# First norm of each layer: the spread weight row read from PSUM, means on VectorE, turns by half tile, filler products

**Profile.** One profiled execution on the slowest core, in us unless ns is written; L12 is line 12 of the kernel. 1 busy time (PEld: TensorE's weight loads), 2 busy tenths in 40 slices (PEclk: granted clock), 3 DMA queues, 4 the chain that ended last, 5 costly groups with the idle time before them and its releaser, 6 DMA issues.

```text
span 1379.3 us, 19995 instructions
## 1 busy us (share of the span) xinstructions
PE 1343.1 (97%) x6992; PEld 1054.8 (76%) x6992; DVE 924.2 (67%) x2021; ACT 597.7 (43%) x1248; POOL 787.7 (57%) x599
## 2 busy tenths in 40 slices
PE   7999999999999999999889999999999999999997
PEld 5888877777777877778577888777777778777784
DVE  4587866646684357999547787665566842599983
ACT  4423334343433145777453432433334321477771
POOL 4566644454445665768655576455444457557783
PEclk9999999999999999999889999999999999999999
DMA  5436422223221579999632242222222127699994
GB/s 156 132 100 174 123 73 85 61 80 105 79 74 62 192 283 344 365 372 363 137 124 77 61 137 78 79 78 73 78 95 91 62 77 270 238 381 370 362 341 101
DMA packets 115067, 225.35 MB, mean 163 GB/s; under 512 B 18667, under 2 KB 28325, under 8 KB 114959
## 3 DMA queue, kind: packets, MB, share of 16 engines
q1 hardware_dynamic: 102526, 198.64, 42.5%
q0 software_dynamic: 9936, 16.81, 5.3%
q10 hardware_dynamic: 2496, 8.52, 1.6%
HBM read 216.52 MB, written 31.25 MB: 180 GB/s over the span
## 4 chain that ended last, share of the span: by engine, by line
PE 88%; DVE 6%; ACT 2%; issue 2%; POOL 1%; DMA 1%; POOLq 0%; SPq 0%; ACTq 0%; DVEq 0%
PE bank L996 23%; PE bank L998 22%; PE bank L997 22%; PE bank L1192 4%; PE bank L1313 3%; PE bank L1204 3%; PE bank L1225 3%; PE bank L1273 2%; PE bank L1215 1%; PE bank L1146 1%; DVE probs L2065 1%; POOL w_lo L847 1%; PE bank L1021 1%; PE bank L1283 1%; PE bank L1332 1%
## 5 line engine op out<-in xcount | busy, mean ns | idle before, releaser
L841 POOL TENSOR_SCALAR w_hi<-raw 128x1024 fp32r<-128x1024 f32 (+2 forms) x142 | 149.1, 1050 | 408.9 <-PE bank L998 405.7
L847 POOL TENSOR_TENSOR w_lo<-raw,w_hi 128x512 fp32r<-128x512 f32 (+2 forms) x288 | 359.3, 1268 | 16.4 <-ACT w_hi L1776 4.6
L997 PE MATMUL bank<-w_hi,hT_lo 128*128 128x512 f32 (+2 forms) x696 | 259.1, 372 | 0.0
L996 PE MATMUL bank<-w_lo,hT_hi 128*128 128x512 f32 (+2 forms) x576 | 216.0, 375 | 1.8 <-DVE hT_lo L1880 1.0
L998 PE MATMUL bank<-w_hi,hT_hi 128*128 128x512 f32 (+2 forms) x576 | 212.2, 368 | 0.0
L996 PE MATMUL bank<-hT_lo,w_hi 128*128 128x512 f32 x384 | 159.5, 415 | 0.0
L998 PE MATMUL bank<-hT_hi,w_hi 128*128 128x512 f32 x384 | 150.8, 393 | 0.0
L997 PE MATMUL bank<-hT_hi,w_lo 128*128 128x512 f32 x384 | 150.1, 391 | 0.0
L997 PEld LDWEIGHTS bank<-w_hi,hT_lo 128*128 128x128 f32 x696 | 131.7, 189 | 20.4
L996 PEld LDWEIGHTS bank<-w_lo,hT_hi 128*128 128x128 f32 x576 | 108.9, 189 | 21.1 <-issue 1.9
L998 PEld LDWEIGHTS bank<-w_hi,hT_hi 128*128 128x128 f32 x576 | 108.9, 189 | 17.9
(11 more groups left out here) (367 smaller groups left out, 2910.5 us busy)
## 6 DMA issues: line engine op xcount, KB each, us to landing
raw<-in_w_gate SPq DMA_DIRECT2D x48, 512.0 KB, 3.8
work<-in_w_ff_gate SPq DMA_DIRECT2D x46, 512.0 KB, 6.6
work<-in_w_ff_up SPq DMA_DIRECT2D x46, 512.0 KB, 9.0
work<-in_w_ff_down SPq DMA_DIRECT2D x23, 1024.0 KB, 9.7
raw<-in_w_in SPq DMA_DIRECT2D x40, 512.0 KB, 3.6
raw<-in_w_branch SPq DMA_DIRECT2D x24, 512.0 KB, 3.7
w_lo_raw<-in_w_ff_down SPq DMA_DIRECT2D x10, 1024.0 KB, 9.6
X<-in_w_ff_gate SPq DMA_DIRECT2D x20, 512.0 KB, 5.9
```

Source lines behind the costliest of these rows:

```text
L841: nc.gpsimd.tensor_scalar(w_hi[:, two, :, 0:w], raw[:, slot, :, 0:w], 1.0, 0.0, ALU.mult, ALU.add).then_inc(split_hi, 1)
L847: last = nc.gpsimd.tensor_tensor(w_lo[:, two, kk, 0:w], raw[:, slot, kk, 0:w], w_hi[:, two, kk, 0:w].bitcast(F32), ALU.subtract)
L996: nc.tensor.matmul(out_ap, s_hi, m_lo, start=start, stop=False)
L997: nc.tensor.matmul(out_ap, s_lo, m_hi, start=False, stop=False)
```

**Starting point.**

- median of 3 runs: 1382.76 us
- profiled execution: 1381.07 us, span 1379.3 us
- PE busy: 1343.1 us, 97% of the span
- DVE busy: 924.2 us, 67%
- ACT busy: 597.7 us, 43%
- POOL busy: 787.7 us, 57%
- chain that ended last: PE 88%, DVE 6%, ACT 2%, issue 2%

**Task.**

```python
def rms_norm(x, g):
    xf = x.astype(jnp.float32)
    y = xf * lax.rsqrt(jnp.mean(xf * xf, axis=-1, keepdims=True) + EPS)
    return (y * g.astype(jnp.float32)).astype(x.dtype)

for l in range(DEPTH):                      # DEPTH = 2
    h = rms_norm(x, norm_mix_g[l])          # 512 x 1024
    x = x + hybrid_mixer(h, ...)            # begins with proj = h @ w_in
    h = rms_norm(x, norm_ffn_g[l])
    x = x + hier_moe(h, ...)
```

**Patch.** The spread row goes to banks G[2] and G[3] and stays there; VectorE reads it from PSUM. The mean moves from ScalarE to VectorE, each just ahead of its scaling, and the third scaling comes ahead of the first low-half subtraction, the fourth ahead of the second. A turn waits for each half tile by itself. TensorE runs products whose results nobody uses: 7 before and 3 after the spread in layer 0, 16 and 14 in layer 1, where the spread now also waits until the expert rows are all added (its banks were in use until then). The turn of the parameter rows moves behind the last tile's turn.

```diff
-                    nc.tensor.matmul(G[a][:, :], one, mix_gain[0:1, a * 512:(a + 1) * 512], start=True,
+                    nc.tensor.matmul(G[2 + a][:, :], one, mix_gain[0:1, a * 512:(a + 1) * 512], start=True,
                                      stop=True).then_inc(gain_spread, 1)
+            def warm_ones(n):
+                for _ in range(n):
+                    nc.tensor.matmul(G[0][:, 0:P], o_rows[:, 1, 1, :], o_rows[:, 1, 1, :], start=True, stop=True)
             def norm_turn(t):
-                pe.wait_ge(xn_done, 2 * (t + 1))
                 if t >= 2:
                     pe.wait_ge(nlo_done, 2 * (t - 1))
                 for a in range(2):
+                    pe.wait_ge(xn_done, 2 * t + a + 1)
...
-                spread_gain(ones[0:1, :].bitcast(F32) if l else o_rows[0:1, 1, 1, :])
-                if l == 0:
+                if l:
+                    keep_warm(16)
+                    pe.wait_ge(summed_up, l)
+                    spread_gain(ones[0:1, :].bitcast(F32))
+                    keep_warm(14)
+                else:
+                    warm_ones(WARM_FIRST)
+                    spread_gain(o_rows[0:1, 1, 1, :])
+                    warm_ones(WARM_SECOND)
                     pe.wait_ge(pre_i, 16)
                 norm_turn(0)
                 norm_turn(1)
-                pe.wait_ge(par, 16 * 6)
-                nc.tensor.transpose(G[TT - 1][:, 0:N_ROWS], prow[:, :],
-                                    ident[0:N_ROWS, 0:N_ROWS]).then_inc(par_turned, 1)
...
                             if 1 <= t < TT - 1:
                                 norm_turn(t + 1)
+                            if t == TT - 2:
+                                pe.wait_ge(par, 16 * 6)
+                                pe.wait_ge(xn_done, 2 * TT)
+                                nc.tensor.transpose(G[TT - 1][:, 0:N_ROWS], prow[:, :],
+                                                    ident[0:N_ROWS, 0:N_ROWS]).then_inc(par_turned, 1)
...
                 nc.scalar.activation(ptmp[:, b:b + 2, :].rearrange("p a n -> p (a n)"), X[:, t, :], ACT.Square,
                                      accum_out=row_ss[:, 0, t:t + 1]).then_inc(ss_act, 1)
-                act.wait_ge(ss_act, t + 1)
-                nc.scalar.activation(row_ms[:, 0, t:t + 1], row_ss[:, 0, t:t + 1], ACT.Copy, scale=1.0 / D_MODEL,
-                                     bias=EPS).then_inc(ms_done, 1)
...
                 for t in range(3):
-                    if t == (0 if l else 1):
-                        for a in range(2):
-                            act.wait_ge(gain_spread, a + 1)
-                            nc.scalar.activation(mix_gain[:, a * 512:(a + 1) * 512], G[a][:, :],
-                                                 ACT.Copy).then_inc(gain_ready, 1)
                     norm_squares(t)
                 norm_hi(0)
                 norm_squares(3)
                 norm_hi(1)
+                for t in range(2, TT):
+                    norm_hi(t)
                 act.wait_ge(par_turned, 1)
                 nc.scalar.activation(pcol[:, :], G[TT - 1][:, 0:N_ROWS], ACT.Copy).then_inc(pcol_ready, 1)
-                for t in range(2, TT):
-                    norm_hi(t)
...
+            def norm_mean(t):
+                v.wait_ge(ss_act, t + 1)
+                nc.vector.tensor_scalar(row_ms[:, 0, t:t + 1], row_ss[:, 0, t:t + 1], 1.0 / D_MODEL, EPS, ALU.mult,
+                                        ALU.add).then_inc(ms_done, 1)
             def norm_scale(t):
                 v.wait_ge(rs_done, t + 1)
                 for a in range(2):
                     cols = slice(a * 512, (a + 1) * 512)
+                    if t == 0:
+                        v.wait_ge(gain_spread, a + 1)
                     nc.vector.scalar_tensor_tensor(xn[:, t, cols], X[:, t, cols], row_rs[:, 0, t:t + 1],
-                                                   mix_gain[:, cols], ALU.mult, ALU.mult).then_inc(xn_done, 1)
+                                                   G[2 + a][:, :], ALU.mult, ALU.mult).then_inc(xn_done, 1)
...
-                v.wait_ge(gain_ready, 2)
+                norm_mean(0)
                 norm_scale(0)
+                norm_mean(1)
                 norm_scale(1)
+                norm_mean(2)
+                norm_scale(2)
                 norm_lo(0)
-                norm_scale(2)
+                norm_mean(3)
+                norm_scale(3)
                 norm_lo(1)
-                norm_scale(3)
                 norm_lo(2)
                 norm_lo(3)
```

More of the change, by code:

```diff
@@ L36 @@
 RAW_SLOTS = 3
+WARM_FIRST, WARM_SECOND = 7, 3
 UNIT_KT = 2
@@ L465, in hybrid_block @@
         gain_spread = sem("gain_spread")
-        gain_ready = sem("gain_ready")
         hi_by_left = sem("hi_by_left")
@@ L559, in hybrid_block @@
         w_known = sem("w_known")
-        early_sems = [par, row_par, gain_in, x_gained, gain_spread, gain_ready, hi_by_left, *raw_in, split_hi, split_done, unit_used, par_turned, pcol_ready,
+        early_sems = [par, row_par, gain_in, x_gained, gain_spread, hi_by_left, *raw_in, split_hi, split_done, unit_used, par_turned, pcol_ready,
                       lam_summed, lam_exped, gains_ready, ss_act, ss_dve, ms_done, rs_done, xn_done, nt_done,
```

**Outcome.** Run time stayed within half a per cent, up by 0.21%.

The kernel after takes 1385.14 us (median of 11 runs, 1383.37 to 1387.99) against 1382.53 us (11 runs, 1381.6 to 1383.62): 2.6 us more by the medians, ratio 1.0021, 95% interval 1.0014 to 1.0029. The profiled execution took 1385.17 us.

The account below looks back on a forecast made before the run. VectorE was taken to bound the kernel where the change acts. Layer 1's +2 to +2.6 us and layer 0's -1 to +0.5 were summed to about +1.8 us: 1384.6 us, range 1382.4 to 1386.8.

Parts of the forecast that it names:

- VectorE bounds the first norm: Layer 1: VectorE's eight scalings and eight low-half subtractions take 10.7 us of the 11.45 us to the last tile's first product.
- The round trip of mean and root: Tiles 1, 2 and 3: VectorE works or waits 0.97 us from mean to scaling, formerly hidden; 2.9 us a layer.
- The whole loss of layer 1: Layer 1: 2.9 us of mean-to-scaling time against about 0.7 us of former idle, so +2 to +2.6 us expected.
- A warm TensorE clock gains little: Where the change acts: TensorE waits for VectorE, so a warm clock gains little; no size given.
- A head start of 1 to 2 us in layer 0: Layer 0: scaling reads the bank directly, starting near 6.6 instead of 9.16; against the loss, -1 to +0.5 us.
- The sum, about +1.8 us: Both layers' shifts together, carried to the end because TensorE is fully fed behind the first unit: about +1.8 us.
- In layer 1 the copies of the weight row were not on the path: Layer 1: the first scaling waited for POOL's root, not for ScalarE's two copies of the spread row.
- The way to the other side: Half-wise turns and warm clock fill waits, layer 0 keeps its head start, layer 1 loses nothing: about 1381; faster by over 0.2%: 0.12.

**Why the prediction was right, and where it was not.**

The forecast was 1384.6 us, slower by about 1.8; measured were 1385.14 us against 1382.53, 2.6 us slower by the medians, ratio 1.0021 (1.0014 to 1.0029). The main cause is the one that the forecast named: each mean stands on VectorE just ahead of its own scaling and behind the scaling of the tile before, so that at three tiles of each layer VectorE waits, on the path, for its own mean and POOL's root. With the means alone put back on ScalarE the kernel took 1382.42 us against 1381.99 for the kernel before (ratio 0.9999); with the means alone moved to VectorE in the kernel before it took 1386.53 us (1.0031). A second cost was not in the forecast: the new order of VectorE's queue, which in layer 1 took as much as the means.

| kernel | layer 0: last row tile's first product, us | layer 1: the same, from the rows' reload, us | ratio to the kernel before (95%) |
|---|---|---|---|
| before | 21.84 | 16.95 | 1 |
| after | 21.48 | 19.30 | 1.0021 (1.0014 to 1.0029) |
| after, means back on ScalarE | 21.26 | 18.16 | 0.9999 (0.999 to 1.0008) |
| after, VectorE's order of before | 22.90 | 18.20 | 1.0019 (1.001 to 1.0028) |
| after, both | 19.29 | 17.15 | 0.9983 (0.9974 to 0.9992) |
| after, no fillers | 22.66 | 20.46 | 1.0031 (1.0019 to 1.0042) |
| before, means on VectorE | 24.31 | 18.56 | 1.0031 (1.0019 to 1.0043) |

The two middle columns, the marks, are times of one traced execution each. Their shifts against the kernel before add up to the measured difference within 1 us in every row: TensorE is fed behind the norm, and a late first unit is not won back.

- **VectorE bounds the first norm.** Right. From 691 to 707 us of the changed kernel its scalings and subtractions make up 35% and 23% of the chain that ended last.
- **The round trip of mean and root costs 0.97 us at three tiles, 2.9 us a layer; with the 0.7 us that VectorE idled before, +2 to +2.6 us in layer 1.** The mechanism was right, the term too large. A mean took 0.15 us on VectorE (0.20 on ScalarE, which the forecast went by), and the three trips took 0.74, 0.73 and 0.72 us on the chain, 2.2 us together. With the means alone moved in the kernel before, the mark of layer 1 came 1.6 us later.
- **The whole loss of layer 1 was put down to these trips.** This step failed. The new order of VectorE's queue, the third and fourth scaling ahead of the first and second subtraction, was not charged at all. With the means alone put back the mark of layer 1 came down by 1.14 us, with VectorE's order of before alone by 1.10, with both by 2.15. A subtraction frees the bank that a later turn needs, and the products ahead of that turn on TensorE need it too; put behind a scaling, it holds up the last tile's turn, and the last subtraction then waits 1.03 us with nothing else to do (0.18 before). That the mark moved by 2.35 us, inside the forecast, is luck: a term that was too large stood in for one that was left out.
- **A warm TensorE clock gains little, since TensorE waits.** The reason failed. Without the fillers, the products that nobody uses, the eight turns of the third tile in layer 1 took 1.91 us and those of the fourth 1.56, instead of 1.03 each; the mark came 1.2 us later in each layer, and the kernel took 1386.64 us (ratio 1.0031, with an interval that overlaps that of the changed kernel). TensorE waits in the sum, but each turn lies between a scaling and a subtraction, and so its own length is on the path. Against the kernel before, though, no gain is left in layer 1: there the same turns took 1.04 and 1.09 us without any filler, and with means and order both put back the mark is still 0.20 us later.
- **A head start of 1 to 2 us in layer 0, and perhaps scalings that no longer slow down, against the loss: -1 to +0.5 us there.** Right: the mark moved by -0.36 us. The head start was mostly spent on the means and the order: with these two put back the last row tile's first product came at 19.29 us instead of 21.84, 2.55 us earlier.
- **The sum, about +1.8 us.** The two parts, +2 to +2.6 and -1 to +0.5, add up to +1 to +3.1 us, with the middle at about +2.05 and not 1.8. The marks moved by 2.0 us together.
- **In layer 1 the copies of the weight row were not on the path.** Right: from the reload to the first scaling 5.42 us passed, 5.50 before.
- **The way to the other side, half-wise turns and a warm clock that fill the waits,** did not come true in the change as it stands. A gain lay in the change all the same: without the moved means and the new order the kernel took 1378.97 us against 1381.55.

Open: how the loss in layer 0 divides between means and order. In both runs that put back only one of them the granted clock fell there (0.50 from 14 to 18 us with the means put back, 0.68 from 18 to 22 us with the order put back), so the clock is mixed into both marks. With the order alone put back the first product also came 1.37 us later than in the changed kernel, since POOL's first split of the weights stands behind the third root. Open too is which of the rest, the row read from PSUM, the turns by half tile or the fillers, earned the 2.55 us: only the fillers were taken out alone.

**What to carry to other kernels.**

Before a tiny step moves to the engine that bounds a stage, look at where it lands in that engine's queue: if its result goes out to another engine and comes back, the whole trip is on the path when the next entry waits for it. A 0.15 us mean stood for 0.73 us of the chain at a tile here. Whether a mean on VectorE would be free with another tile's work between it and its scaling was not run. And an operation that frees a buffer can cost time when it stands behind one that only gets ahead, 1.1 us in layer 1 here: read the order of a queue by who waits for each entry's output or its bank, on all engines. In layer 0, with the means on VectorE, the same order let POOL start on the weights earlier (11.82 us against 13.63).

**What the runs showed of the hardware that was not expected.**

The weight row in PSUM made the scalings beside POOL's splits faster. The groups of VectorE in layer 0 (busy us, mean ns of one | idle before), the kernel before:

```profile
L1872 DVE SCALAR_TENSOR_TENSOR mixed<-X,row_rs,probs 128x512 f32<-128x512 f32 x8 | 6.8, 890 | 8.6 <-ACT probs L1756 8.2 <-POOL row_rs L829 0.5
```

and the kernel after:

```profile
L1884 DVE SCALAR_TENSOR_TENSOR mixed<-X,row_rs,bank 128x512 f32<-128x512 f32 x8 | 5.7, 744 | 3.7 <-POOL row_rs L829 2.8 <-PE bank L1010 0.9
```

With both inputs in SBUF the pairs of scalings beside POOL's splits took 1.91 and 2.07 us, and a pair of splits beside them 2.02; with one input in PSUM the pairs of scalings there took 1.41, and the pairs of splits 1.57. With the means alone moved in the kernel before, and so with both inputs in SBUF, the pairs of scalings beside the splits took 2.36 and 2.37 us and the pairs of splits 2.32 and 2.35. The Trainium skill, page "SBUF — State Buffer", section "SBUF: two separate sides", says that VectorE with two SBUF inputs and GpSimd reading SBUF take a shared pair of ports in turn, one for its whole instruction while the other waits; the trace agrees.

TensorE's clock fell while the engine was busy without a gap. The stretches of TensorE in layer 1 of the kernel after (stretch, busy, instructions, granted clock, DMA share, GB/s):

```profile
687.00:688.00 1.00, 1.00 (x3) 1.00 0.13 37
688.00:689.00 1.00, 1.00 (x3) 0.61 0.99 360
...
694.00:695.00 1.00, 1.00 (x3) 0.50 0.11 45
```

The engine had waited 0.70 us for the rows to be added, began the spread at 686.90 us, and dropped to the lower level (1.2 GHz) at about 688.2 us, in the middle of the spread. The 14 fillers behind the spread then took 6.12 us and held the first turn until 695.29, though its rows had been scaled by 693.70. With the means put back on ScalarE TensorE was busy from 682.90 us on, and the granted clock was 0.50 from 685 to 687 us, 1.00 from 688 to 691 and 0.50 again from 692 to 694. With VectorE's order of before the clock stayed at 1.00 in this stretch, and the same 14 fillers took 3.47 us. So a fixed number of fillers is a wager on the clock; in the changed kernel the first subtraction stood behind the third scaling anyway, and hid it.
